# One context block instead of two ahead of the gathers, and modulation in TensorE's four column groups, in a two-layer hybrid attention and expert-retrieval kernel

### Which function is being tuned?

```python
for l in range(DEPTH):
    sh1, sc1, g1, sh2, sc2, g2 = modulation(c[:, None, :], w_mod[l], b_mod[l])
    csh1, csc1, cg1, csh2, csc2, cg2 = modulation(c_ctx, w_mod[l], b_mod[l])
    p_lat = modulate(x_lat, sh1, sc1) @ w_in[l]
    p_ctx = modulate(x_ctx, csh1, csc1) @ w_in[l]
    ...
    y_lat = token_mixers(p_lat, o_lat, *mix_params)      # attention, gMLP, conv; @ w_out
    x_lat_new = layer_norm(ALPHA * x_lat + g1 * y_lat, ln1_g[l], ln1_b[l])
    f_lat = peer_ffn(modulate(x_lat_new, sh2, sc2), ...)
    x_lat_new = layer_norm(ALPHA * x_lat_new + g2 * f_lat, ln2_g[l], ln2_b[l])
    # the same for the context stream in layer 0 only

def peer_ffn(h, w_q, sub_keys, u_tab, v_tab):            # per block of 128 tokens
    q = (xb @ w_q).reshape(T, PEER_HEADS, 2, PEER_QDIM // 2)
    s = jnp.einsum('thpd,hpkd->thpk', q, sub_keys)
    s_top, i_top = lax.top_k(s, PEER_TOPK)
    ...                                                  # 16 best of 16 x 16 pairs
    act = jax.nn.gelu(jnp.einsum('thkd,td->thk', u_tab[experts], xb))
    w = gate * act
    return jnp.einsum('thk,thkd->td', w, v_tab[experts])
```

### What was edited?

In the front of layer 0 only the first context block (block 4) goes through attention, output projection and queries; block 5 does so beside the gathers, right behind block 4's queries. The input projection and the convolution of both stay in the front. A modulation chunk is now two of the eight k-slices at 1024 columns, and its matmuls go to four column groups of TensorE; its scale and shift columns are turned from on-chip rows by TensorE instead of going to device memory and back. The sub-key stage and the order of the first loads move, the latent rows come later, three queries' slots (PRE) stand ahead of the first head in both layers, two norm steps are fused into one each, and block 4's leaving step comes three heads later.

```diff
-BMC = 6 * D // BW
-MFIRST = 2 * D // BW
+MODS = 6
+MG = 4
 UR, VR = 8, 6
 EIGHTH = TOPK // 8
 AHEAD = 2
@@ -51,21 +51,20 @@
 WIN = 32
 PAIRS = PH // 2
 WP = 4
-TAP_SLOTS = 16
 BLOCKS = [NB, NLAT]
-PRE = [6, 6]
+PRE = 3
...
-FRONT = [[("M", 0, (0, MFIRST)), ("L", 0, ()), ("I", 0, (4, 5)), (("D", 0, (4, 5)), ("M", 0, (MFIRST, BMC)), ("T", 0, (4, 5))),
-          ("C", 0, (4, 5)), ("K", 0, ()), ("F", 0, (0, 1))],
+FRONT = [[(("K", 0, ()), ("M", 0, (0, 2 * MG))), (("L", 0, ()), ("I", 0, (4, 5))), (("D", 0, (4,)), ("M", 0, (2 * MG, 5 * MG)), ("T", 0, (4, 5))),
+          (("C", 0, (4, 5)), ("M", 0, (5 * MG, 6 * MG))), ("F", 0, (0,))],
          [("I", 1, (3,)), (("D", 1, (0,)), ("T", 1, (0, 1, 2, 3))), ("C", 1, (0, 1, 2, 3)), ("K", 1, ()), ("F", 1, (0,))]]
-BESIDE = [[("G", 0, (0, 1)), ("I", 0, (0, 1, 2, 3)), (("D", 0, (0,)), ("T", 0, (0, 1, 2, 3))), ("C", 0, (0, 1, 2, 3)), ("F", 0, (2,)), ("G", 0, (2,)),
-           ("D", 0, (1, 2, 3)), ("W", 0, (18,)), ("F", 0, (3, 4, 5)), ("G", 0, (3, 4, 5)), ("M", 1, (0, BMC)), ("L", 1, ()), ("I", 1, (4, 5)),
-           ("W", 0, (37,)), ("I", 1, (0, 1)), ("W", 0, (45,)), ("I", 1, (2,))],
+BESIDE = [[("G", 0, (0,)), ("D", 0, (5,)), ("F", 0, (1,)), ("G", 0, (1,)), ("I", 0, (0, 1, 2, 3)), (("D", 0, (0,)), ("T", 0, (0, 1, 2, 3))),
+           ("C", 0, (0, 1, 2, 3)), ("F", 0, (2,)), ("G", 0, (2,)), ("D", 0, (1, 2, 3)), ("W", 0, (18,)), ("F", 0, (3, 4, 5)), ("G", 0, (3, 4, 5)),
+           ("M", 1, (0, 6 * MG)), ("L", 1, ()), ("I", 1, (4, 5)), ("W", 0, (37,)), ("I", 1, (0, 1)), ("W", 0, (45,)), ("I", 1, (2,))],
...
+def leaves(layer, g):
+
+    p = (g - LAG) // PH - 1
+    if layer == 0 and g == PH + LAG + 3:
+        return 0
+    if g % PH != LAG or p < (1 if layer == 0 else 0):
+        return None
+    return p
...
+            self.context = layer == 0 and members[0] < NCTX
+            self.loads = not self.context or members[0] == 0
+            g["f_rows"] = 80 if self.loads else 0
...
-                    cs = slice((s.c0 + c) * BW, (s.c0 + c + 1) * BW)
-                    sp.dma_start(dst, a["w_mod"][s.layer][:, cs].rearrange("(p k) n -> p k n", p=P)).then_inc(ready, 16)
-                    if s.layer:
-                        if c == 0:
-                            earlier(sp, s, "q_s", "fo_ev")
-                        sp.dma_start(brow[0:2, slot, :], a["b_mod"][s.layer, cs].partition_broadcast(2)).then_inc(ready, 16)
+                    g, part = divmod(s.c0 + c, MG)
+                    w = a["w_mod"][s.layer][:, g * D:(g + 1) * D].rearrange("(p k) n -> p k n", p=P)
+                    flat_dst = dst.rearrange("p k n -> p (k n)").rearrange("p (k n) -> p k n", k=2)
...
-            def mod_columns(s):
-
-                for stream in range(2):
-                    src = modd[s.layer, stream, 0:2 * D].rearrange("(r p) -> r p", p=P)
-                    sp.dma_start(modr[stream * 2 * KD:(stream + 1) * 2 * KD, :], src).then_inc(S["mc_ld"], 16)
+            def bias_rows(s):
+
+                if s.layer:
+                    earlier(sp, s, "ph_h", "q_s")
+                b = a["b_mod"][s.layer].rearrange("(g q n) -> q g n", g=MODS, q=4)
+                for q in range(4):
+                    sp.dma_start((bias1 if s.layer else bias0)[streams(q), :, :], b[q].partition_broadcast(2)).then_inc(S["b_ld"], 16)
...
+                to = modd[s.layer].rearrange("s (g q n) -> q s g n", g=MODS, q=4)
+                for q in range(4):
+                    sp.dma_start(to[q][:, lo:hi, :], modst[streams(q), lo:hi, :]).then_inc(S["m_st"], 16)
...
-            m0, l0, i0, d0, m1, t0, c0, k0, f0 = flat(front[0])
+            k0, m0, l0, i0, d0, m1, t0, c0, m2, f0 = flat(front[0])
             g0 = beside[0][0]
-            bias_rows(m0, 0)
-            for c in range(m0.chunks()):
+            for c in range(WP):
                 chunk(m0, c)
-                if c == 1:
-                    small_weights(l0)
+            bias_rows(m0)
+            for c in range(WP, m0.chunks()):
+                chunk(m0, c)
+                if c == WP + 1:
                     sub_keys(k0)
-            for c in range(WP):
-                chunk(i0, c)
-            store_mod(m0)
-            mod_columns(l0)
-            for c in range(WP, i0.chunks()):
+            chunk(i0, 0)
+            small_weights(l0)
+            for c in range(1, i0.chunks()):
                 chunk(i0, c)
             for c in range(m1.chunks()):
-                if c % 8 == 0:
-                    bias_rows(m1, c)
                 chunk(m1, c)
-            for c in range(f0.chunks()):
-                chunk(f0, c)
+            for c in range(m2.chunks()):
+                chunk(m2, c)
             for c in range(2):
                 chunk(g0, c)
             store_mod(m1)
-            sp.wait_ge(*S.of(c0, "c_pe", 2))
-            sp.wait_ge(*S.of(d0, "at_pv", d0.gives["at_pv"]))
             mixer_rows(f0)
+            for c in range(f0.chunks()):
+                chunk(f0, c)
+            store_mod(m2)
...
-            pool.dma_start(X[:, NLAT:NB, :], a["ctx"][0].rearrange("(b p) d -> p b d", p=P)).then_inc(s_load0, 16)
+            pool.dma_start(X[:, NLAT:NB, :], a["ctx"][0].rearrange("(b p) d -> p b d", p=P)).then_inc(s_loadc, 16)
+            pool.wait_ge(S["lw_ev"], 1)
...
-                        w = weights(s, c)
-                        if c >= 2:
-                            pe.wait_ge(*S.of(s, "m_ev", c - 1))
-                        elif s.front:
-                            earlier(pe, s, "m_ev")
-                        for k in range(KD):
-                            mm = pe.matmul(PS[0:2, bank0 + c % 2, 0:BW], cond[:, :, k], w[:, k, :], start=(k == 0), stop=(k == KD - 1))
+                        w = weights(s, c).rearrange("p k n -> p (k n)").rearrange("p (k n) -> p k n", k=2)
+                        g, part = divmod(c, MG)
+                        if part == 0 and g >= 2:
+                            pe.wait_ge(*S.of(s, "m_ev", g - 1))
+                        elif c == 0 and s.front:
+                            earlier(pe, s, "m_ev", "lw_ev")
+                        for k in range(2):
+                            for q in range(4):
+                                mm = pe.matmul(PS[streams(q), bank0 + g % 2, 0:BW], cond[:, :, 2 * part + k], w[:, k, q * BW:(q + 1) * BW],
+                                               start=(part == 0 and k == 0), stop=(part == MG - 1 and k == 1), skip_group_check=True)
...
+                            tr = pe.transpose(columns[:, q, at:at + 2], modst[streams(q), g, k * P:(k + 1) * P], ident[streams(q), streams(q)])
...
-                    if i >= 1:
-                        c = i - 1
-                        if s.layer:
-                            bias = brow[0:2, place_of[(s.chunk, c)][2], :]
-                            dve.wait_ge(s_w2[place_of[(s.chunk, c)][2]], place_of[(s.chunk, c)][3])
-                        else:
-                            dve.wait_ge(*S.of(s, "b_ld", 16 * (c // 8 + 1)))
-                            bias = brow0[0:2, (c % 8) * BW:(c % 8 + 1) * BW]
-                        dve.wait_ge(*S.of(s, "m_mm", c + 1))
-                        dve.tensor_tensor(modrow(s, s.c0 + c), PS[0:2, bank0 + c % 2, 0:BW], bias, ALU.add).then_inc(S["m_ev"], 1)
+                    if i >= 1 and i % MG == 0:
+                        g = i // MG - 1
+                        at = s.c0 // MG + g
+                        if g == 0:
+                            dve.wait_ge(S["b_ld"], 64 * (s.layer + 1))
+                        dve.wait_ge(*S.of(s, "m_mm", i))
+                        for q in range(4):
+                            ins = dve.tensor_tensor(modst[streams(q), at, :], PS[streams(q), bank0 + g % 2, 0:BW], (bias1 if s.layer else bias0)[streams(q), at, :], ALU.add)
+                        ins.then_inc(S["m_ev"], 1)
...
-                    ch(normalise(X[:, t, :], X[:, t, :], t))
-                    ch(dve.tensor_tensor(X[:, t, :], X[:, t, :], frow(s, 1), ALU.mult))
-                    ch(dve.tensor_tensor(X[:, t, :], X[:, t, :], frow(s, 2), ALU.add))
+                    ch(dve.scalar_tensor_tensor(X[:, t, :], X[:, t, :], mv[:, t, 0:1], frow(s, 1), ALU.subtract, ALU.mult))
+                    ch(dve.scalar_tensor_tensor(X[:, t, :], X[:, t, :], rstd[:, t:t + 1], frow(s, 2), ALU.mult, ALU.add))
...
-                    ch(normalise(h, X[:, t, :], t))
-                    ch(dve.scalar_tensor_tensor(h, frow(s, 3), 1.0, h, ALU.add, ALU.mult))
-                    tell(dve.tensor_tensor(h, h, frow(s, 4), ALU.add), s, "ph_h", j + 1)
+                    ch(dve.scalar_tensor_tensor(h, X[:, t, :], mv[:, t, 0:1], frow(s, 3), ALU.subtract, ALU.mult))
+                    tell(dve.scalar_tensor_tensor(h, h, rstd[:, t:t + 1], frow(s, 4), ALU.mult, ALU.add), s, "ph_h", j + 1)
...
-                for _ in range(PRE[layer]):
+                for _ in range(PRE):
```

(57 more changed lines are left out.)

121 lines of the change are left out of this document (65 added, 56 removed).

### Where does the old version spend its time?

One profiled execution on the slowest core, in us unless ns is written; L12 is line 12 of the kernel. 1 busy time (PEld: TensorE's weight loads), 2 busy tenths in 40 slices (PEclk: granted clock), 3 DMA queues, 4 the chain that ended last, 5 costly groups with the idle time before them and its releaser, 6 DMA issues. The chain is left out here.

```text
span 4625.3 us, 37297 instructions
## 1 busy us (share of the span) xinstructions
PE 2998.5 (65%) x11572; PEld 1311.6 (28%) x11572; DVE 2881.3 (62%) x6937; ACT 822.0 (18%) x1929; POOL 2832.8 (61%) x2575
## 2 busy tenths in 40 slices
PE   6874975687678765555665556564887655555555
PEld 4453631442233222111321213353444211111111
DVE  1458886776689844656666631677769756665651
ACT  2312332142011101101311101321321100110100
POOL 0013776577767765777677662035676777777774
PEclk8987986898889888766877778777898877777878
DMA  6526999999999999999999996269999999999998
GB/s 194 191 92 208 367 363 340 365 351 384 384 351 400 384 368 326 398 368 360 346 392 383 348 366 199 82 227 324 360 381 373 353 382 376 378 377 371 395 390 298
DMA packets 573835, 1537.73 MB, mean 332 GB/s; under 512 B 86622, under 2 KB 238872, under 8 KB 573624
## 3 DMA queue, kind: packets, MB, share of 16 engines
q0 software_dynamic: 369568, 1345.63, 76.8%
q1 hardware_dynamic: 204072, 189.72, 12.7%
HBM read 1532.97 MB, written 2.20 MB: 332 GB/s over the span
## 5 line engine op out<-in xcount | busy, mean ns | idle before, releaser
L1238 PE MATMUL PS<-arena,spread 128*32 128x512 f32 x5120 | 1623.8, 773 | 1017.7 <-DMA arena<-in_peer_v_dram,turned_i 1012.1
L1603 DVE CUSTOM_DVE_ANT_0 arena<-arena,H2V 128x1024 f32<-128x1024 f32 x1280 | 1536.7, 1222 | 876.9 <-DMA arena<-in_peer_u_dram,lists 870.7
L626 POOL DMA_INDIRECT arena<-in_peer_u_dram,lists x1280 | 1414.5, 1105 | 1032.2 <-DVE lists L1589 539.6
L640 POOL DMA_INDIRECT arena<-in_peer_v_dram,turned_i x1280 | 1411.0, 1102 | 732.5 <-PE PS L1238 393.6
L1238 PEld LDWEIGHTS PS<-arena,spread 128*32 128x32 f32 x5120 | 324.9, 127 | 2130.0 <-issue 2096.3
L1188 PE MATMUL PS<-hTl,arena 128*128 128x128 f32 (+2 forms) x1280 | 251.8, 358 | 39.6 <-DMA arena<-in_peer_w_q_dram 38.0
L982 PE MATMUL PS<-arena,cond 128*2 128x256 f32 x768 | 203.5, 427 | 90.2 <-DMA arena<-in_b_mod_dram 64.3
L665 ACT ACTIVATE arena<-PS 128x256 f32<-128x256 f32 (+4 forms) x230 | 111.0, 483 | 768.6 <-PE PS L1188 488.2
L1188 PEld LDWEIGHTS PS<-hTl,arena 128*128 128x128 f32 x1280 | 198.4, 208 | 84.2 <-DMA arena<-in_peer_w_q_dram 40.6
L1012 PE MATMUL PS<-arena 128*128 128x256 f32 x784 | 193.1, 405 | 18.1 <-DMA arena<-in_w_in_dram 12.9
L665 ACT ACTIVATE spread<-turned_w 32x16 f32<-32x16 f32 x320 | 71.9, 225 | 717.1 <-DVE turned_w L1619 664.8
(11 more groups left out here) (169 smaller groups left out, 2816.8 us busy)
## 6 DMA issues: line engine op xcount, KB each, us to landing
arena<-in_w_mod_dram SPq DMA_DIRECT2D x48, 1024.0 KB, 6.1
arena<-in_peer_w_q_dram SPq DMA_DIRECT2D x48, 1024.0 KB
arena<-in_w_in_dram SPq DMA_DIRECT2D x26, 1024.0 KB, 5.9
arena<-in_w_out_dram SPq DMA_DIRECT2D x24, 1024.0 KB, 5.2
arena<-in_peer_u_dram,lists POOLq DMA_INDIRECT x1280, 6.6
arena<-in_peer_v_dram,turned_i POOLq DMA_INDIRECT x1280, 6.6
arena<-modd SPq DMA_DIRECT2D x21, 512.0 KB, 9.5
arena<-in_w_in_dram SPq DMA_DIRECT2D x40, 256.0 KB, 4.7
```

The lines of the kernel that those rows point to most:

```text
L626: pool.indirect_dma_start(uring[:, k % UR, :], None, a["peer_u"], bass.IndirectOffsetOnAxis(ap=idx[:, column:column + 1], axis=0)).then_in ...
L640: pool.indirect_dma_start(vring[:, slot, :], None, a["peer_v"], bass.IndirectOffsetOnAxis(ap=turned_i[:, pair % TKS, i:i + 1], axis=0)).th ...
L1238: mm = pe.matmul(PS[WIN * c:WIN * (c + 1), j, :], spread[:, i * WIN:(i + 1) * WIN], vring[:, slot, j * 512:(j + 1) * 512], start=(pair % P ...
L1603: dve.tensor_tensor_reduce(uring[:, k % UR, :], uring[:, k % UR, :], x, 1.0, 0.0, ALU.mult, ALU.add, actv[:, col:col + 1]).then_inc(S["g_u ...
```

### How long did it take before?

| | |
|---|---|
| time, median of 3 runs | 4636.16 us (4613.81 to 4646.36) |
| the profiled execution | 4627.35 us, its span 4625.3 us |
| busy in the span | TensorE 2998.5, VectorE 2881.3, GpSimd 2832.8, ScalarE 822.0 us |
| moved by DMA | 1537.73 MB, mean 332 GB/s |
| first U gather, first V gather of layer 0 | 331.4 us, 466.0 us |
| last V gather starts | 4600.5 us |
| VectorE waits for U rows, TensorE for V rows, in all | 870.7 us, 1012.1 us |

### What was expected?

Transfers were taken to bound the kernel wherever gathers run in full. The earlier first gather less 15 and 34 us left about 65; 12 and 20 more made 97, so 4636 - 97, about 4538 us, between 4480 and 4595.

### Faster or slower?

The kernel now needs 3.6% less time.

The changed kernel takes 4471.3 us (median of 10 runs), the kernel before 4639.8 us (median of 10). The ratio is 0.964, with a 95% interval of 0.9612 to 0.9668: 3.6% faster, some 168 us. One of the ten executions of the changed kernel took 6140.6 us, for a reason that its record does not show, and is in the median but not in the ratio, which compares fast executions alone. The nine others lie between 4448.6 and 4490.4 us. The profiled execution has a span of 4460.3 us against 4625.3 us, 165.0 us less. It moves 1550.28 MB against 1537.73 MB.

What follows compares the result with a forecast made beforehand.

Steps and rivals of the forecast that it cites:

- the main mechanism: Whole kernel: transfers bound it where gathers run in full, so unused transfer time ahead of 466 us and total bytes count.
- The front: Layer 0 before the first gather: earlier projections, shorter attention and output projection bring that gather about 105 to 120 us earlier.
- Projections: Front, start at 77.5 us: fewer loads first and columns turned on TensorE give about 42 us, 35 saved.
- attention with modulation: Front, 132.6 to 219 us: half the units, matmuls in four column groups, should need about 45 us, 40 saved.
- The output projection for one block, its settling and shorter query chunks: Front: one block saves about 14 of 27.4 us of output projection; settling and shorter query chunks about 15 more.
- The ramp: 331.4 to 466 us: block 1's attention, output projection and queries run inside it with VectorE already busy; 15 us added.
- The price of the second weight loads: Output and query weights loaded once more, 4 + 8 chunks of 1 MB at 368 GB/s, about 34 us given back.
- Modulation's weights and the fused norms: Both layers: w_mod in 8 KB runs instead of 1 KB, with fused normalisation, saves some 20 us, with little behind it.
- Layer 1's start: Layer 1 starts its gathers after three slots of queries instead of six, saving about 12 us.
- The strongest way to a slower kernel: Block 1's chain, paced with the gathers, stretches the ramp as the front shrinks: about 4665 us; slower given 0.02.

### Why was the prediction wrong?

The prediction was 4538 us with a range from 4480 to 4595; the time is 4471.3 us, 9 us below the range. The direction and the main mechanism (what counts is the transfer time that stays unused ahead of the first V gather, and the bytes moved) were right. The gain of 97 us was too small by about 70: 43 of them are the ramp, the stretch from the first U gather to the first V gather, which was put 15 us longer and got 28 us shorter; some 31 lie in heads 24 to 48 of layer 0, where modulation of layer 1 runs.

**Main cause of the measured outcome.** The first V gather starts at 322.1 us instead of 466.0, 143.9 us earlier, with about the same number of bytes moved by then (81 MB, 80 MB before). Ahead of that point the DMA engines stood partly idle (before, busy share 0.48 in the front, which is all ahead of the first U gather, and 0.68 in the ramp; after, 0.69 and 0.87); from there to layer 0's last gathers they are busy 98 to 99% of the time in both. By head 24 (the heads are the steps of the gathers, 48 in layer 0), 41.4 us are given back: 402.3 MB were moved in that stretch against 390.4, weights read twice, which is 33 us at 365 GB/s. After it 62.5 us are gained: 38.0 in heads 24 to 30, where layer 1's modulation is moved at 409 instead of 363 GB/s; 12.6 from there to layer 0's last V gather, no more than kernels that are alike there differ by; and 11.9 in layer 1. 143.9 - 41.4 + 62.5 = 165.0, the difference of the spans.

**What the parts are worth, each undone alone in the changed kernel.** With both context blocks ahead of the gathers again the kernel took 4494.1 us (23 us more by the medians, 30 by the spans). With modulation in one column group it took 4502.6 us (31 more), with modulation's weights in 1 KB pieces 4500.7 us (29 more), with the old order of the first loads 4482.2 us (11 more, which is inside the spread of the executions). The order of the blocks, which the change is named after, is thus less than a fifth of the gain, though it brings 77.9 of the 143.9 us at the first V gather (the column groups bring 25.1, the order of the first loads 7.1; what brings the rest was not taken apart). The four do not add up to 168 us and need not: the parts hide one another. The columns turned on the chip, the convolution beside the last modulation chunks and the fused norms were not undone alone.

**The front: right.** The first U gather was predicted 105 to 120 us earlier and came 115.7 us earlier. Projections were to start 35 us earlier and started 29.6 us earlier; attention with modulation was to save 40 us, and from the start of attention to the output projection 49.1 us were saved (111.2 to 62.1 us). The output projection for one block, its settling and shorter query chunks were to save 29 us, and 38.3 were saved from the start of that projection to the first U gather. The terms add up to 104 us, while the sum took some 114. What the prediction did not separate is one block's attention from the column groups beside it. With both blocks ahead and four column groups the stretch of attention is 75.1 us, with one block and one column group 81.6, with both parts 62.1, and 111.2 in the kernel before: 36 us for the column groups, 30 for the one block, 49 together, each with the rest of the change. In one group modulation outlasts the one block's attention by 40 us.

**The ramp: the step that failed.** The prediction took the ramp, where VectorE was busy 117.6 of 134.6 us, and added 15 us for block 5's stages (the second context block's) that would run inside it. It got 28 us shorter, a miss of 43 us. Nothing was subtracted for what leaves the ramp, and how much of block 5's work would fall in it was not counted. The first operation of each top-key search, ahead of the first V gather, before and after:

```profile
L1519 DVE MAX8 H2V<-PS x24: 292/298/300, 339.6 to 414.1; 128x8 f32<-128x128 f32 x24
```

```profile
L1572 DVE MAX8 H2V<-PS x13: 257/299/300, 216.6 to 258.4; 128x8 f32<-128x128 f32 x13
```

24 searches before, 13 after, each a chain of five operations of 281 to 297 ns: block 5's searches went behind its attention and projection, past the start of the V gathers. What came in instead costs VectorE less: one score maximum of 422 ns for a head of attention, and a projection's pieces. VectorE's busy time fell from 117.6 to 97.2 us, 20.4 of the 28.2 us; five operations and two loads of 92 ns make a search some 1.6 us, an estimate of 18 us for the eleven. With both blocks ahead of the gathers again, and all else as in the changed kernel, the searches are 25:

```profile
L1572 DVE MAX8 H2V<-PS x25: 257/299/301, 261.2 to 344.4; 128x8 f32<-128x128 f32 x25
```

There VectorE is busy 123.1 us and the ramp is 139.7 us, 5 us longer than before the change: the order of the blocks is what shortened it. That VectorE paces it is read from its busy share, 0.87, 0.91 and 0.88 in the three ramps, against 0.54, 0.56 and 0.56 for TensorE, and was not tested by itself.

**The price of the second weight loads: a little low.** Predicted 34 us for 12 MB, measured 41 us between the first V gather and head 24. Against the kernel with both blocks ahead again, the changed one gives back 55 us there (77.9 down to 22.8), of which 34 are the bytes at 368 GB/s; the other 21 us would be the searches and TensorE work that were moved, not removed; no run took them apart.

**Modulation's weights and the fused norms: the other step that was too small.** They were put at 20 us for both layers, with pieces of 8 KB; the pieces are of 4 KB. Heads 24 to 30, which hold layer 1's modulation, took 360.7 us before and 322.7 after, 38 us less; by head 38 the gain is 51 us above that at head 24, of which 13 lie in a stretch where kernels that are alike there differ by up to 18. The 1 KB pieces put back cost 22.8 us of the 38. The remaining 15 are neither TensorE's time (324.0 us with one column group) nor the bias transfers (364.6 us for the kernel before with the bias fetched ahead). What fits is the stretch right behind the stage, first in the kernel before, then in the changed one (the last three numbers are granted clock, DMA share and GB/s):

```profile
1785.00:1850.00 65.00, 27.49 (x132) 13.82 (x126) 35.34 (x82) 17.79 (x49) 38.31 (x34) 0.76 0.90 306
```

```profile
1667.00:1732.00 65.00, 37.45 (x122) 8.76 (x118) 40.35 (x83) 12.17 (x25) 49.53 (x43) 0.71 1.04 398
```

65 us at 306 instead of 398 GB/s are 65 x 92 / 398 = 15 us. What held the kernel before up is, by its trace, a wait of TensorE for layer 1's small weights, whose loads are issued once modulation's result is stored:

```profile
PE PS L989 <- DMA gqk<-in_k_norm_g_dram: 23.8, 1, 23.8
```

```profile
PE PS L1035 <- DMA gqk<-in_k_norm_g_dram: 1.9, 1, 1.9
```

In those 23.8 us TensorE sums no V rows, and GpSimd waits 16.9 us for it with the next gathers. The changed kernel stores and loads in the same order, but its stage of small weights first turns the columns that it has on the chip and then leaves four slots to other work before it waits. In the kernel before with the bias fetched ahead the wait is 24.6 us and the 65 us behind the stage move 304 GB/s; with 1 KB pieces, with one column group or with both blocks ahead in the changed kernel the wait is 3.8 us at most and they move 385 to 399. That was read from the traces and not undone alone, so it is argued, not shown.

**Layer 1's start: right in size, wrong in cause.** 12 us were predicted for three slots of queries instead of six, and layer 1 does gain 12. But with six slots put back its gathers start 20 us later and the kernel takes 4470.9 us, as long as without. A likely reading, not measured by itself, is that VectorE must do the searches either way, ahead of the gathers or between their first products. From layer 0's last V gather to the end the kernel before, and the one with only its bias fetched ahead, need 1802.6 and 1804.0 us; the changed kernel and its four variants with three slots need 1789.1 to 1797.3, and the one with six slots 1795.3. Which of those pieces makes that difference stays open.

**The strongest way to a slower kernel** was that block 5's chain would stretch the ramp by as much as the front shrinks. It needed the ramp to be longer than before, and it was shorter. (Its 4665 us should be 4670: 4636 and 34 for the bytes.)

### What carries over to other kernels?

Where a later phase is bound by transfers, work put beside it is paid only in bytes and in the engine that paces its start; so count for that engine what leaves the start as well as what enters it, operation by operation, before adding anything. When two stages run side by side in the front, what cutting each one saves does not add up: here modulation in four column groups saved 36 us and one block's attention instead of two 30 us, and together they saved 49. Weight pieces of 4 KB instead of 1 KB were worth most here where the DMA engines were full already (22.8 us in layer 1's modulation stage, 2.7 us at the first U gather), and starting layer 1's gathers 20 us earlier was worth nothing, most likely as the work that was ahead of them only moved in between. Before an engine that everything passes through waits for small loads, give it other work: in the kernel before one such wait held the sums of V rows for 23.8 us.

### What did the runs show of the hardware?

The size of the packets can slow down DMA engines that are all busy. In layer 1's modulation stage a 1 KB packet took 49.5 ns of an engine in the kernel before (20.7 bytes per ns), a 4 KB packet 163.5 ns in the changed one (25.0 bytes per ns), with the busy share at 1.00 and 1.03. The Trainium skill, "DMA: Bandwidth & Descriptors", section "Why small descriptors are slow (HBM only)", tells of a fixed cost of about three cycles per packet on 32-byte beats; for 1 KB against 4 KB that would be (32 + 3) x 4 / (128 + 3) = 1.07, an estimate of 7% more time per byte by that page. The traces show 21% more between these two kernels, and 16 and 15% within one stage of one kernel (49.5 ns against 170.9 for the 4 KB rows of the gathers in the kernel before, 48.8 against 169.2 in the changed kernel with 1 KB pieces). The direction agrees, the size does not, and the measurement decides.

Four column groups did not give four times the speed. Modulation's 768 matmul records kept TensorE busy for 203.5 us before, 95.0 us in four groups and 189.5 us in one group of the new kernel, a factor of 2.0 to 2.1. The Trainium skill, "TensorEngine Tiling (Array Packing)", section "Theoretical Speedup", allows up to 4 for so narrow a stationary side; the trace stays at half of it. Part of this may be the clock, which no run holds equal: from 20 to 40 us the changed kernel, then the one with one group, show

```profile
20.00:40.00 20.00, 9.56 (x97) 4.92 (x98) 5.40 (x15) 5.48 (x9) 2.27 (x3) 0.67 0.90 285
```

```profile
20.00:40.00 20.00, 19.55 (x98) 8.37 (x96) 2.07 (x5) 3.35 (x5) 0.00 (x0) 1.00 0.94 296
```

TensorE that finishes its chunk early and waits for the next, busy for 9.56 of 20 us, was granted 0.67 of full speed on average, so 1.2 GHz for most of that stretch, and TensorE busy for 19.55 of 20 us was granted 1.00, the 2.4 GHz level.
